# Two-layer hybrid encoder on one core: window keys and the first window queries loaded during the differential attention, into the memory of its even heads

## The chip, the cores and the metric

One NeuronCore of one Trainium2 chip runs the whole program. The metric is the device time of one execution in microseconds (us), the median over several runs; lower is better.

## The reference, cut to what matters

The program computes two encoder layers over 2048 tokens of width 1024. Each layer has three head groups that read the same input projection, then one gated output projection and a layer norm:

```python
for l in range(DEPTH):                       # 2 layers
    h = x @ w_in
    c_q, c_kv, k_r, dq, dk, dv, sq, sk, sv, gate = split(h)
    o = concatenate([
        mla_attention(...),                  # 6 heads, full attention
        diff_attention(...),                 # 4 heads, two softmax maps each, full attention
        swa_attention(sq, sk, sv, sink, rel_bias)])  # 6 query heads, 2 key heads, window +-128
    y = (o * silu(gate)) @ w_out
    x = layer_norm(ALPHA * x + y)
```

The part that the change is about is the last group. A block of 128 queries sees three blocks of 128 keys: scores = q k / 8 + bias (a band that also masks), a softmax with one more logit per head (the sink), times the values:

```python
sc = einsum('bnqgrd,bnkgd->bngrqk', q, kw) * scale + bias
m = maximum(max(sc), sink);  p = exp(sc - m);  p = p / (sum(p) + exp(sink - m))
o = einsum('bngrqk,bnkgd->bnqgrd', p, vw)
```

## The kernel before, in words

`build` (L57) runs each layer as five stages, one after the other: `input_projection` (L197), `latent_attention` (L950), `diff_attention` (L1353), `window_attention` (L1689) and `output_projection` (L1993). Each stage is a block of its own: five engines run their own instruction streams, ordered by semaphores written out by hand, and all engines meet at a barrier at the block's end. When a stage's context closes, `clear` (L113) clears its semaphores and all engines meet once more (L115). Memory that outlives a stage is in two groups. `carried` (L123) holds what passes from the projection to the first two attentions; it is released between `diff_attention` and `window_attention`, with a clear and a barrier of its own (L165). `early_output` (L1652) holds what the window attention prepares for the output projection; it is released at the layer's end, with the barrier at L1683.

**Differential attention.** Four heads of 16 query blocks are worked through in order, 64 units in all. The two head parities have separate operands: even heads use `carry["q_op"]`, `carry["k_op"]` (both in the tile `firsts`), `carry["v_op"]` (in `rows`) and `carry["band"]`; odd heads use `q_odd`, `k_odd` and `band_odd` in the first 8960 of the 12288 columns of the tile `weights`, and a value tile of their own. TensorE makes scores (L1442 and L1448), turns the probabilities (L1460) and multiplies them with the values (L1475). VectorE takes maxima (L1577), ScalarE exponentials (L1513), and GpSimd mixes the two maps (L1561 to L1570). The DMA queue of SyncE (SP) waits for the outputs of a head, stores them (L1409) and loads the head two further on (`load_diff_head`, L932).

**Window attention.** There are 16 query blocks `qb` of 6 heads; a unit is one block of one head. In SP's order, the stage loads the sinks (L1749) and the band of biases (L1750, one DMA of 1152 KB). Then come four chunks `c` of 512 tokens. Each has the queries' high and low parts (L1755, two DMAs), the keys' high parts twice and their low parts (L1760, L1762, three DMAs) and the values (L1764). After these come eight tiles of `w_out` (L1768), the gate (L1769) and two constants (L1772). Only then does SP come to the stores of the outputs (L1778) and, after the fourth block, to the load of `o_in` (L1784). The six DMAs of a chunk count up one semaphore `loaded[c]`.

TensorE first waits for `zeroed`, the memset of the lower half of the low keys by GpSimd (L1788). It runs two matmuls per unit (L1809, L1810) into a ring of five PSUM banks, turns the probabilities two blocks later (L1821) and multiplies them with the values three blocks later (L1833). VectorE starts with a wait for `consts` (sinks and band, L1954) and one small operation (L1955). Its main operation (L1920) adds the band and takes the minimum of a unit. ScalarE takes the exponential (L1866), GpSimd multiplies a block with its inverse sums (L1794). VectorE copies the block's output into `o_rows`, a ring of four (L1951), for which the store of four blocks ago must be done. The waits that the change moves are these:

```python
if h == 0 and (qb == 0 or (z - 1) * P % CH == 0):
    pe.wait_ge(loaded[(z - 1) * P // CH], LOADS)      # in scores(): all six DMAs of a chunk
...
pe.wait_ge(zeroed, 1)
for n in range(NB + 3):
```

**Output projection.** It has its own tiles `x_in` and `res` of two slots each, and uses `w_hi`, `w_lo`, `z_hi` and `o_in` of `early_output`.

## Time and profile before

| what | value |
|---|---|
| median of 3 runs (lowest, highest) | 4144.4 us (4141.1, 4144.46) |
| the profiled execution, own time | 4146.74 us |
| its span in the trace | 4144.9 us |
| TensorE matmul busy | 3791.2 us (91%) |
| VectorE, ScalarE, GpSimd busy | 2231.5 us (54%), 1659.1 us (40%), 2494.2 us (60%) |
| mean granted clock of TensorE | 0.973 of full |

The span runs from the first to the last recorded instruction; the execution's own time has 1.8 us more around it. Busy shares are means over five stages with different limits. The differential attention ends and the window attention begins at about 1712 to 1717 us in the first layer and at about 3780 to 3786 us in the second.

### The profile page before, as it was taken

To read this page: it belongs to the slowest core of one execution; us is meant where nothing else is said; L and a number is where in the kernel's file an instruction comes from. 1 tells how busy PE (TensorE), PEld (TensorE's weight loads), DVE (VectorE), ACT (ScalarE), POOL (GpSimd) and SP (SyncE) were. 2 spreads that over 40 slices of the span, in tenths; PEclk is the share of its full clock that TensorE was granted. 3 is DMA by queue.
4 is the path that set the end of the run, shared out by engine and by line. 5 is a ranking of instruction groups with operands and counts; after the bars stand their busy time and mean duration, and the time that the engine had idled before them with its cause. 6 is when DMAs were issued, how large, how long until landed. Compare 5 with 4: busy or idle time off the path is not lost. (4 is left out here: it accounts for less than half of the span.)

```text
span 4144.9 us, 51199 instructions
## 1 busy us (share of the span) xinstructions
PE 3791.2 (91%) x19002; PEld 2624.7 (63%) x19002; DVE 2231.5 (54%) x3655; ACT 1659.1 (40%) x2882; POOL 2494.2 (60%) x1393
## 2 busy tenths in 40 slices
PE   8999999999989999689989999999999899996898
PEld 8788774545546566457787887755555455664577
DVE  3012135555569999575530121356554799995754
ACT  3112114333358888561031121133333588884610
POOL 1221327877769999654512213177777699996555
PEclk9999999999999999899999999999999899998999
DMA  5333534233320220435353335312333201205353
GB/s 175 127 137 114 167 118 98 55 84 70 88 55 2 54 55 6 102 108 185 128 179 124 135 117 168 119 39 55 72 69 72 55 15 42 56 6 108 105 183 131
DMA packets 182238, 391.37 MB, mean 94 GB/s; under 512 B 18110, under 2 KB 99240, under 8 KB 171112
## 3 DMA queue, kind: packets, MB, share of 16 engines
q1 hardware_dynamic: 181128, 386.70, 33.2%
q8 instruction: 152, 2.49, 0.3%
q10 hardware_dynamic: 864, 1.41, 0.2%
q14 instruction: 94, 0.77, 0.1%
HBM read 254.88 MB, written 135.67 MB: 94 GB/s over the span
## 5 line engine op out<-in xcount | busy, mean ns | idle before, releaser
L1270 POOL TENSOR_TENSOR mla_sum_pool<-mla_sum_pool,mla_probs 128x1024 f32<-128x1024 f32 (+1 forms) x336 | 783.3, 2331 | 232.4 <-ACT mla_probs L1231 207.8
L1288 DVE TENSOR_REDUCE carry_row_max<-psum 128x1 f32<-128x512 f32 x688 | 473.3, 691 | 448.2 <-PE psum L1103 442.8
L1231 ACT ACTIVATE mla_probs<-psum 128x1024 f32<-128x1024 f32 x384 | 373.3, 1021 | 721.9 <-PE psum L1140 717.3
L1513 ACT ACTIVATE diff_probs<-psum,diff_shift 128x1024 f32<-128x1024 f32 x512 | 566.6, 1112 | 194.8 <-DVE diff_shift L1584 189.0
L1577 DVE TENSOR_REDUCE diff_row_max<-psum 128x1 f32<-128x1024 f32 x512 | 612.8, 1218 | 53.2 <-PE psum L1448 38.3
L1460 PE MATMUL psum<-ident,diff_probs 128*128 128x128 f32 x2048 | 329.9, 284 | 107.0 <-DVE diff_turned L1611 73.5
L615 PE MATMUL psum<-in_x_hi,in_w_hi 128*128 128x512 f32 x1024 | 405.1, 396 | 2.7 <-ACT in_mla_val L724 2.7
L615 PE MATMUL psum<-carry_firsts,in_w_hi 128*128 128x512 f32 x1024 | 405.9, 396 | 0.0
L615 PE MATMUL psum<-in_x_hi,in_w_lo 128*128 128x512 f32 x1024 | 402.4, 393 | 0.0
L1460 PEld LDWEIGHTS psum<-ident,diff_probs 128*128 128x128 f32 x2048 | 215.7, 141 | 285.5 <-issue 190.5
L1153 PE MATMUL psum<-mla_probs,mla_v_op 128*64 128x512 f32 x1536 | 373.2, 607 | 0.0
L1565 POOL TENSOR_TENSOR diff_probs<-diff_probs 128x1024 f32<-128x1024 f32 x128 | 304.0, 2375 | 22.8 <-ACT diff_probs L1520 4.6
L1570 POOL TENSOR_TENSOR diff_probs<-diff_probs 128x1024 f32<-128x1024 f32 x128 | 303.9, 2374 | 10.0
L510 POOL CAST in_w_hi<-in_w_raw 128x1024 fp32r<-128x1024 f32 x64 | 66.6, 1041 | 361.9 <-PE psum L615 361.9
L571 PE MATMUL psum<-carry_weights,in_x_hi 128*128 128x384 f32 x1024 | 267.6, 342 | 13.6 <-DVE carry_weights L851 13.5
L1125 PE MATMUL psum<-carry_weights 128*128 128x512 f32 x768 | 257.7, 417 | 5.4 <-PEq L115 3.6
L1567 POOL TENSOR_TENSOR diff_probs<-diff_probs,diff_ratio 128x1024 f32<-128x1024 f32 x128 | 242.8, 1897 | 0.0
L615 PEld LDWEIGHTS psum<-in_x_hi,in_w_hi 128*128 128x128 f32 x1024 | 195.0, 190 | 47.3 <-issue 4.0
L615 PEld LDWEIGHTS psum<-in_x_hi,in_w_lo 128*128 128x128 f32 x1024 | 194.8, 190 | 43.8
L615 PEld LDWEIGHTS psum<-carry_firsts,in_w_hi 128*128 128x128 f32 x1024 | 194.6, 190 | 41.9
L926 DVE TENSOR_TENSOR in_out<-psum,in_out 128x1024 fp32r<-128x1024 f32 x32 | 39.1, 1221 | 331.8 <-ACT in_out L810 331.7
L1794 POOL TENSOR_TENSOR win_probs<-win_probs,win_inv 128x384 f32<-128x384 f32 (+1 forms) x192 | 149.9, 816 | 112.5 <-DVE win_inv L1936 112.5
(206 smaller groups left out, 7389.0 us busy)
## 6 DMA issues: line engine op xcount, KB each, us to landing
in_w_raw<-in_w_in SPq DMA_DIRECT2D x64, 512.0 KB, 3.9
split_d<-in_out SPq DMA_DIRECT2D x64, 512.0 KB, 2.6
raw_d<-in_out SPq DMA_DIRECT2D x32, 512.0 KB, 2.6
mq_d<-in_out SPq DMA_DIRECT2D x48, 256.0 KB, 3.4
mk_d<-in_out SPq DMA_DIRECT2D x48, 256.0 KB, 4.0
carry_firsts<-split_d SPq DMA_DIRECT2D x48, 256.0 KB, 7.9
carry_weights<-split_d SPq DMA_DIRECT2D x48, 256.0 KB, 7.6
early_queries<-split_d SPq DMA_DIRECT2D x16, 768.0 KB, 19.8
```

Source lines behind the costliest of these rows:

```text
L571: last = nc.tensor.matmul(psum[:, bank, 0:GROUP], xt[:, k, at], w[:, k, :], start=(k == 0 and n == 0), stop=(k == KD - 1 and n == 2))
L615: last = nc.tensor.matmul(psum[:, tile_slot(g) + ch, :], w[:, s, k, :], xt[:, k, ch * CH:(ch + 1) * CH], start=(k == 0 and n == 0), stop=( ...
L1125: nc.tensor.matmul(psum[:, S0 + 2 * (s % 2) + a, :], k_[b][:, keys], q_[b][:, at], start=(m == 0), stop=False)
L1153: last = nc.tensor.matmul(psum[a * DV:(a + 1) * DV, PV, :], v_op[:, b, kb, :], probs[:, s % RING, a * CH:(a + 1) * CH], start=(kb == 0), s ...
L1231: nc.scalar.activation(probs[:, s % RING, :].rearrange("p (a n) -> p a n", n=CH), psum[:, S0 + 2 * (s % 2):S0 + 2 * (s % 2) + 2, :], ACT.E ...
L1270: nc.gpsimd.tensor_tensor(acc, start, probs[:, s % RING, mine], ALU.add).then_inc(pool_added, 1)
L1288: nc.vector.tensor_reduce(row_max[:, u % 2, qb, n:n + 1], psum[:, sweep_bank(g), :], AX.X, ALU.max).then_inc(maxed, 1)
L1460: last = nc.tensor.transpose(psum[:, TURN, k * P:(k + 1) * P], probs[:, n % DEEP, kb * P:(kb + 1) * P], ident[:, :])
L1513: nc.scalar.activation(dst[:, half * HALF:(half + 1) * HALF].rearrange("p (a n) -> p a n", n=CH), banks(n, m, half), ACT.Exp, bias=shift[: ...
L1565: nc.gpsimd.tensor_tensor(probs[:, n % DEEP, 0:HALF], probs[:, n % DEEP, 0:HALF], probs1[:, n % DEEP1, 0:HALF], ALU.add).then_inc(mixed, 1)
L1570: nc.gpsimd.tensor_tensor(probs[:, n % DEEP, HALF:SEQ], probs[:, n % DEEP, HALF:SEQ], third, ALU.add).then_inc(mixed, 1)
L1577: nc.vector.tensor_reduce(row_max[:, n % 2, m, half:half + 1], banks(n, m, half), AX.XY, ALU.max).then_inc(maxed, 1)
```

## The change

The release of `carried` moves from the boundary between differential and window attention to the layer's end. `early_output` takes `queries`, `keys`, `keys_lo`, `w_hi`, `w_lo`, `z_hi` and `o_in` out of the carried tiles `weights`, `firsts` and `rows`. In `diff_attention`, after the store of head 2, SP issues five more DMAs: all keys (three) and the queries of chunk 0 (two). GpSimd runs the memset of the low keys after its last mixing. In the window stage no key is loaded, and the band comes in two DMAs. The values have a semaphore of their own (`v_loaded`), which TensorE waits for ahead of the product with the values instead of ahead of the scores. Queries of chunks 1 to 3 are loaded after the values of their chunk. TensorE waits for a chunk's queries when it comes to the chunk's first block. `x_in` and `res` of the output projection are now parts of `w_raw`.

```diff
--- before.py
+++ after.py
@@ -93,10 +93,10 @@
                 diff_attention(shared, layer, carry, split_d, v_d, band_d, side_d, block_d, o_d, totals)
-            with ExitStack() as ahead:
-                early = early_output(shared, layer, ahead)
-                window_attention(shared, layer, early, sink, split_d, v_d, band_f_d, raw_d, w_out, subln, c_pairs, o_d)
-                output_projection(shared, layer, early, src, raw_d, o_d, totals, ln_g, ln_b, dst)
+                with ExitStack() as late:
+                    early = early_output(shared, layer, carry, late)
+                    window_attention(shared, layer, early, sink, split_d, v_d, band_f_d, raw_d, w_out, subln, c_pairs, o_d)
+                    output_projection(shared, layer, early, src, raw_d, o_d, totals, ln_g, ln_b, dst)
 def stage(shared, name):
@@ -132,8 +134,8 @@
     firsts = sb("firsts", [P, 4 * SEQ], F32R)
-    rows = sb("rows", [P, NB * DV])
-    pair = sb("pair", [P, 2, CH])
+    rows = sb("rows", [P, NB * DV + 2 * CH])
+    pair = rows[:, NB * DV:NB * DV + 2 * CH].rearrange("p (a n) -> p a n", a=2)
     ups = sb("ups", [P, 2 * MLA_HEADS * (NOPE + 2 * ROPE)], F32R)
@@ -147,8 +149,15 @@
         "q_op": maps(firsts, 0), "k_op": maps(firsts, 1),
-        "x_rows": rows[:, :], "v_op": rows[:, :].rearrange("p (b d) -> p b d", d=DV),
-        "rot_a": pair[:, 0, :], "rot_b": pair[:, 1, :], "o_out": pair[:, :, :],
+        "x_rows": rows[:, 0:NB * DV], "v_op": rows[:, 0:NB * DV].rearrange("p (b d) -> p b d", d=DV),
+        "o_in": rows[:, :].rearrange("p (k n) -> p k n", n=2 * P),
+        "rot_a": pair[:, 0, :], "rot_b": pair[:, 1, :], "o_out": pair,
+        "queries": weights[:, :].rearrange("p (c h n) -> p c h n", c=NCH, n=CH),
+        "keys": part(firsts, 0, 2 * SEQ).rearrange("p (h n) -> p h n", n=SEQ),
+        "keys_lo": part(firsts, 1, 2 * SEQ).rearrange("p (h n) -> p h n", n=SEQ),
+        "w_hi": weights[:, 0:KD * D].rearrange("p (k n) -> p k n", n=D),
+        "z_hi": weights[:, KD * D:KD * D + 4 * KD * P].rearrange("p (b k n) -> p b k n", b=2, n=2 * P),
+        "w_lo": firsts[:, :].rearrange("p (k n) -> p k n", n=D),
         "uq_hi": ups[:, :].rearrange("p (b n) -> p b n", b=2),
@@ -157,7 +166,7 @@
     names = ["loaded", "v_loaded", "lam_loaded", "o_stored0", "o_stored1", "a_loaded", "s_loaded", "m_loaded",
-             "rest_loaded", "ones_set", "swept", "maxed", "negated", "m_turned", "m_copied"]
+             "rest_loaded", "ones_set", "swept", "maxed", "negated", "m_turned", "m_copied", "keys_loaded", "q_loaded", "zeroed"]
     sems = {n: nc.alloc_semaphore(f"carry{layer}_{n}") for n in names}
@@ -1413,6 +1422,23 @@
                         load(h + 2)
+                    if h == H - 2:
+                        for part in range(2):
+                            rows = slice((T_SK - T_DQ) * P, (T_SK - T_DQ) * P + SWA_KV * SWA_DIM)
+                            src = split_d[part, rows, :].rearrange("(g d) n -> d g n", d=SWA_DIM)
+                            if part == 0:
+                                for r in range(2):
+                                    sp.dma_start(carry["keys"][r * SWA_DIM:(r + 1) * SWA_DIM].bitcast(F32), src
+                                                 ).then_inc(carry_sems["keys_loaded"], 16)
+                            else:
+                                sp.dma_start(carry["keys_lo"][0:SWA_DIM].bitcast(F32), src
+                                             ).then_inc(carry_sems["keys_loaded"], 16)
+                            rows = slice((T_SQ - T_DQ) * P, (T_SQ - T_DQ) * P + SWA_HEADS * SWA_DIM)
+                            sp.dma_start(carry["queries"][part * SWA_DIM:(part + 1) * SWA_DIM, NCH - 1].bitcast(F32),
+                                         split_d[part, rows, 0:CH].rearrange("(h d) n -> d h n", d=SWA_DIM)
+                                         ).then_inc(carry_sems["q_loaded"], 16)
                 for b in range(2):
@@ -1569,6 +1595,10 @@
                                             ).then_inc(mixed, 1)
+                pool.wait_ge(o_ready, (H - 1) * (NB // 2))
+                pool.wait_ge(mixed, 2 * UNITS)
+                nc.gpsimd.memset(carry["keys_lo"][SWA_DIM:P].bitcast(F32), 0.0).then_inc(carry_sems["zeroed"], 1)
             @block.vector
@@ -1649,8 +1679,7 @@
                         output((n - 5) // 2)
-def early_output(shared, layer, ahead):
+def early_output(shared, layer, carry, ahead):
@@ -1658,18 +1687,10 @@
     sb = lambda n, shape, dt=F32: ahead.enter_context(nc.sbuf_tensor(f"early{layer}_{n}", shape, dt))
-    queries = sb("queries", [P, SWA_HEADS * SEQ], F32R)
-    keys = sb("keys", [P, 2 * SWA_KV * SEQ], F32R)
-    early = {
-        "q_op": queries[:, :].rearrange("p (h n) -> p h n", n=SEQ),
-        "k_op": keys[:, 0:SWA_KV * SEQ].rearrange("p (h n) -> p h n", n=SEQ),
-        "k_lo": keys[:, SWA_KV * SEQ:2 * SWA_KV * SEQ].rearrange("p (h n) -> p h n", n=SEQ),
-        "w_hi": queries[:, 0:KD * D].rearrange("p (k n) -> p k n", n=D),
-        "z_hi": queries[:, KD * D:KD * D + 2 * KD * CO].rearrange("p (b k n) -> p b k n", b=2, n=CO),
-        "w_lo": keys[:, 0:KD * D].rearrange("p (k n) -> p k n", n=D),
+    early = {n: carry[0][n] for n in ("queries", "keys", "keys_lo", "w_hi", "w_lo", "z_hi", "o_in")}
+    early |= {
         "w_raw": sb("w_raw", [P, KD, D]),
         "gate": sb("gate", [P, KD, CO]),
-        "o_in": sb("o_in", [P, KD, CO]),
         "sq": sb("sq", [P, NT, CO]),
@@ -1683,7 +1704,7 @@
     ahead.callback(clear)
-    return early, sems
+    return early, carry[1] | sems
 def window_attention(shared, layer, early, sink, split_d, v_d, band_f_d, raw_d, w_out, subln, c_pairs, o_d):
@@ -1693,15 +1714,14 @@
     ctx, sb, sem, two = stage(shared, f"win{layer}")
-    SQ0, SK0 = (T_SQ - T_DQ) * P, (T_SK - T_DQ) * P
+    SQ0 = (T_SQ - T_DQ) * P
     O0 = (MLA_HEADS + DIFF_HEADS) * DV
     RING, TURN0, PV = 5, 5, 7
-    LOADS = 16 * 6
     H = SWA_HEADS
...
     early, shared_sems = early
-    q_op, k_op, k_lo, o_rows = (early[n] for n in ("q_op", "k_op", "k_lo", "o_rows"))
+    queries, k_op, k_lo, o_rows = (early[n] for n in ("queries", "keys", "keys_lo", "o_rows"))
     w_raw, w_hi, w_lo, gate, o_in, z_hi = (early[n] for n in ("w_raw", "w_hi", "w_lo", "gate", "o_in", "z_hi"))
@@ -1719,14 +1739,20 @@
         inv = sb("inv", [P, 2, H])
-        loaded = [sem(f"loaded{c}") for c in range(NCH)]
-        consts, zeroed, negated, scored, topped, exped, gapped, sink_exped = (
-            sem(n) for n in ("consts", "zeroed", "negated", "scored", "topped", "exped", "gapped", "sink_exped"))
+        q_loaded = [shared_sems["q_loaded"]] + [sem(f"q_loaded{c}") for c in range(1, NCH)]
+        v_loaded = [sem(f"v_loaded{c}") for c in range(NCH)]
+        consts, negated, scored, topped, exped, gapped, sink_exped = (
+            sem(n) for n in ("consts", "negated", "scored", "topped", "exped", "gapped", "sink_exped"))
         denoms, inverted, scaled, turn_done, pv_done, o_ready = (
...
             sem(n) for n in ("w_cast", "w_cut", "part_gated", "part_hi", "sq_ready"))
+        def q_op(h, qb):
+            at = qb * P % CH
+            return queries[:, (qb * P // CH - 1) % NCH, h, at:at + P]
         window = lambda qb: (max(qb - 1, 0), min(qb + 2, NB))
@@ -1747,23 +1773,19 @@
                 sp.dma_start(sinks[:, :], sink[layer:layer + 1, :].partition_broadcast(P)).then_inc(consts, 16)
-                sp.dma_start(band[:, :, :], band_f_d.rearrange("h p n -> p h n")).then_inc(consts, 16)
+                for a in range(0, H, GRP):
+                    sp.dma_start(band[:, a:a + GRP, :], band_f_d[a:a + GRP].rearrange("h p n -> p h n")).then_inc(consts, 16)
                 for c in range(NCH):
                     at = slice(c * CH, (c + 1) * CH)
-                    for part in range(2):
-                        src = split_d[part, SQ0:SQ0 + H * SWA_DIM, at].rearrange("(h d) n -> d h n", d=SWA_DIM)
-                        sp.dma_start(q_op[part * SWA_DIM:(part + 1) * SWA_DIM, :, at].bitcast(F32), src
-                                     ).then_inc(loaded[c], 16)
-                    keys = [split_d[part, SK0:SK0 + SWA_KV * SWA_DIM, at].rearrange("(g d) n -> d g n", d=SWA_DIM)
-                            for part in range(2)]
-                    for r in range(2):
-                        sp.dma_start(k_op[r * SWA_DIM:(r + 1) * SWA_DIM, :, at].bitcast(F32), keys[0]
-                                     ).then_inc(loaded[c], 16)
-                    sp.dma_start(k_lo[0:SWA_DIM, :, at].bitcast(F32), keys[1]).then_inc(loaded[c], 16)
                     blocks = slice(c * CH // P, (c + 1) * CH // P)
...
                                  v_d[MLA_HEADS + DIFF_HEADS:V_HEADS, :, blocks, :].rearrange("g p b d -> p g b d")
-                                 ).then_inc(loaded[c], 16)
+                                 ).then_inc(v_loaded[c], 16)
+                    if c:
+                        for part in range(2):
+                            src = split_d[part, SQ0:SQ0 + H * SWA_DIM, at].rearrange("(h d) n -> d h n", d=SWA_DIM)
+                            sp.dma_start(queries[part * SWA_DIM:(part + 1) * SWA_DIM, c - 1].bitcast(F32), src
+                                         ).then_inc(q_loaded[c], 16)
                 for k in range(KD):
@@ -1785,7 +1807,6 @@
             def _(pool):
-                nc.gpsimd.memset(k_lo[SWA_DIM:P, :, :].bitcast(F32), 0.0).then_inc(zeroed, 1)
                 for qb in range(NB):
@@ -1799,15 +1820,15 @@
                     w = (z - a) * P
-                    keys, at = slice(a * P, z * P), slice(qb * P, (qb + 1) * P)
-                    if h == 0 and (qb == 0 or (z - 1) * P % CH == 0):
-                        pe.wait_ge(loaded[(z - 1) * P // CH], LOADS)
+                    keys = slice(a * P, z * P)
+                    if h == 0 and qb * P % CH == 0:
+                        pe.wait_ge(q_loaded[qb * P // CH], 32)
                     if u >= RING:
...
                     dst = psum[:, u % RING, 0:w]
-                    nc.tensor.matmul(dst, q_op[:, h, at], k_op[:, h // GRP, keys], start=True, stop=False)
-                    nc.tensor.matmul(dst, q_op[:, h, at], k_lo[:, h // GRP, keys], start=False, stop=True
+                    nc.tensor.matmul(dst, q_op(h, qb), k_op[:, h // GRP, keys], start=True, stop=False)
+                    nc.tensor.matmul(dst, q_op(h, qb), k_lo[:, h // GRP, keys], start=False, stop=True
                                      ).then_inc(scored, 1)
@@ -1826,6 +1847,8 @@
                         pe.wait_ge(o_ready, qb)
+                    if qb == 0 or (z - 1) * P % CH == 0:
+                        pe.wait_ge(v_loaded[(z - 1) * P // CH], 16)
                     for b in range(2):
@@ -1843,7 +1866,8 @@
                                          early["pairs"][:, DV - 1:DV + 1], start=True, stop=True)
-                pe.wait_ge(zeroed, 1)
+                pe.wait_ge(shared_sems["zeroed"], 1)
+                pe.wait_ge(shared_sems["keys_loaded"], 16 * 3)
                 for n in range(NB + 3):
@@ -1951,7 +1975,7 @@
                         "p (h n) -> p h n", n=P)).then_inc(o_ready, 1)
-                dve.wait_ge(consts, 32)
+                dve.wait_ge(consts, 48)
                 nc.vector.tensor_scalar(neg_sinks[:, :], sinks[:, :], -1.0, None, ALU.mult).then_inc(negated, 1)
@@ -2017,8 +2041,8 @@
         b_row = sb("b_row", [P, D])
-        x_in = sb("x_in", [P, 2, D])
-        res = sb("res", [P, 2, D])
+        x_in, res = early["w_raw"][:, 0:2, :], early["w_raw"][:, 2:4, :]
         stats = sb("stats", [P, 2, 2, 6])
```

## Rows read from the trace of the kernel before

**Rows 1.** Waits, whole span: engine, line, releaser, total us, times, longest.

```profile
PE psum L1809 <- DMA win_v_op<-v_d: 51.1, 3, 25.6
```

**Rows 2.** Timeline, first layer: start us, us, engine, line, operation, [idle before].

```profile
1702.83 2.35 POOL L1570 TENSOR_TENSOR diff_probs<-diff_probs 128x1024 f32<-128x1024 f32 x1
...
1717.56 3.51 POOL L1788 MEMSET early_keys<- 64x4096 f32 x1 [12.38 <-POOLq L165]
...
1717.96 0.43 SPq L1750 DMA_DIRECT2D win_band<-band_f_d  x1
...
1724.25 0.17 DVE L1955 TENSOR_SCALAR win_neg_sinks<-win_sinks 128x6 f32<-128x6 f32 x1 [12.38 <-DMA win_band<-band_f_d]
...
1736.13 0.55 PE L1809 MATMUL psum<-early_keys,early_queries 128*128 128x256 f32 x1 [25.13 <-DMA win_v_op<-v_d]
...
1737.06 0.49 DVE L1920 CUSTOM_DVE_ANT_0 psum<-psum,win_band,win_neg_sinks 128x256 f32<-128x256 f32 x1 [12.63 <-PE psum L1810]
```

**Rows 3.** Timeline, second layer's boundary, VectorE.

```profile
3792.92 0.17 DVE L1955 TENSOR_SCALAR win_neg_sinks<-win_sinks 128x6 f32<-128x6 f32 x1 [12.70 <-DMA win_band<-band_f_d]
...
3805.88 0.49 DVE L1920 CUSTOM_DVE_ANT_0 psum<-psum,win_band,win_neg_sinks 128x256 f32<-128x256 f32 x1 [12.79 <-PE psum L1810]
```

**Rows 4.** SP's part in two barriers: ns, start of first and last.

```profile
L115 SPq EVENT_SEMAPHORE  x1: 17/17/17, 1717.0 to 1717.0; - x1
...
L165 SPq EVENT_SEMAPHORE  x2: 17/17/17, 1717.5 to 3785.8; - x2
```

**Rows 5.** First queries after the band; DMA issues: count, KB, us to landing.

```profile
L1755 SPq DMA_DIRECT2D early_queries<-split_d x2: 648/739/830, 1718.4 to 1719.1; - x2
...
DMA to landing us min/median/max: 9.4/10.8/12.3
...
o_d<-early_o_rows SPq DMA_DIRECT2D x32, 96.0 KB, 2.3
...
early_o_in<-o_d SPq DMA_DIRECT2D x2, 1024.0 KB, 6.4
...
win_band<-band_f_d SPq DMA_DIRECT2D x1, 1152.0 KB, 6.3
```

**Rows 6.** Stretches: busy of PE, PEld, DVE, ACT, POOL, clock, DMA share, GB/s.

```profile
1724.00:1737.00 13.00, 0.87 (x4) 0.90 (x5) 0.17 (x1) 0.00 (x0) 0.00 (x0) 0.50 1.08 225
1742.00:1750.00 8.00, 6.01 (x38) 4.70 (x40) 7.66 (x28) 7.38 (x26) 7.21 (x11) 1.00 1.08 230
1770.00:1780.00 10.00, 9.24 (x58) 6.12 (x60) 8.12 (x28) 7.30 (x24) 5.98 (x8) 1.00 1.02 405
1790.00:1810.00 20.00, 17.91 (x114) 12.58 (x113) 16.26 (x54) 13.66 (x44) 12.39 (x16) 1.00 0.20 55
```

**Rows 7.** Timeline of SP's queue, first layer: the first stores of window outputs.

```profile
1777.48 6.52 SPq L1778 DMA_DIRECT2D o_d<-early_o_rows  x8
```

**Rows 8.** Timeline of VectorE: copies of block outputs into the ring, both layers.

```profile
1768.69 0.56 DVE L1951 COPY early_o_rows<-psum 128x384 f32<-128x384 f32 x1
...
1776.15 0.55 DVE L1951 COPY early_o_rows<-psum 128x384 f32<-128x384 f32 x1
...
1785.58 0.56 DVE L1951 COPY early_o_rows<-psum 128x384 f32<-128x384 f32 x1 [1.80 <-DMA o_d<-early_o_rows]
...
1792.64 0.55 DVE L1951 COPY early_o_rows<-psum 128x384 f32<-128x384 f32 x1
...
3845.32 0.55 DVE L1951 COPY early_o_rows<-psum 128x384 f32<-128x384 f32 x1
...
3862.30 0.55 DVE L1951 COPY early_o_rows<-psum 128x384 f32<-128x384 f32 x1
```

**Rows 9.** Stretches of the differential attention, columns as in rows 6.

```profile
1346.00:1366.00 20.00, 18.61 (x120) 12.13 (x119) 18.27 (x31) 16.00 (x31) 19.43 (x10) 1.00 0.98 210
1596.00:1616.00 20.00, 18.68 (x120) 12.20 (x118) 18.31 (x30) 16.01 (x29) 19.41 (x11) 1.00 0.13 27
```

**Rows 10.** Timeline of SP's queue from 1590 to 1715 us.

```profile
1596.13 116.22 SPq L1409 DMA_DIRECT2D o_d<-diff_o_head  x2
```

## The prediction

> **What bounds the kernel now.** I read the list of waits of the whole span first. It shows one wait of TensorE on a transfer that matters: the first scores of the window attention stand for some 25 us in each layer until chunk 0 is in [rows 1]. The transfer named is the values of chunk 0, since it came last; all six count up one semaphore.
>
> The timeline of the first layer's boundary shows the order. GpSimd ends its last mixing at 1705.2, SP issues the band at 1717.96, VectorE has it at 1724.25 after a wait of 12.38 us, the first matmul comes only at 1736.13, and VectorE's first minimum at 1737.06 [rows 2]. In the second layer the last two are 3792.92 and 3805.88 [rows 3]. So between band and first minimum 12.8 and 13.0 us pass in which only chunk 0 is awaited. The stretches then show TensorE busy 17.91 of 20 us in the middle of the stage [rows 6], so what is lost at its start is not regained.
>
> **The change part by part.**
>
> *Keys and first queries earlier.* SP issues five DMAs after the store of head 2, at 1596; its next work is the store of head 3, 116 us later [rows 10], so nothing is queued behind them. By their shapes they carry three times 1024 KB of keys (64 x 2 x 2048 values of 4 bytes) and twice 768 KB of queries (64 x 6 x 512), 4608 KB or 4.7 MB; at the 230 GB/s at which such transfers run now [rows 6] that is 20.5 us, so they land before 1620, some 90 us before use. What it costs the attention they run beside: in 20 us in which two head loads took 0.98 of the DMA engines, TensorE was busy 18.61 and VectorE 18.27 us; in 20 us with 0.13 it was 18.68 and 18.31 [rows 9]. The difference over a stretch is under 0.1 us. Zero, with 0.1 us as the other bound.
>
> The Trainium skill (SBUF — State Buffer, Who interferes with whom) says that a DMA never contends with a compute engine; the trace agrees.
>
> *The memset.* It takes 3.51 us on GpSimd [rows 2]. Placed after the last mixing it runs from 1705.2 to 1708.7, while the stage goes on until SP's last store at 1711.9 [rows 10]; cost zero, 3.5 us if that cover were gone.
>
> *A barrier moved.* A clear with its barrier takes 0.5 us (SP's part at 1717.0 and at 1717.5) [rows 4]; I take 0.55. It goes from this boundary to the layer's end, where it is on the path as well. Sum zero, but it lets the window stage start 0.55 earlier.
>
> *The start of the window stage.* TensorE finds keys and queries in memory and fills its ring of five banks at once. Next late is the band, which VectorE needs: 6.3 us from issue to landing [rows 5]. It now comes as two DMAs, the second issued one issue time (0.43 us [rows 2]) later. The same 1152 KB have to move, so the second may land between 0 and 0.43 us later than the one did; I take 0.2. The first minimum follows VectorE's small operation by about 0.25 us (0.17 of it the operation). Layer one: 1724.25 - 0.55 + 0.2 + 0.25 = 1724.15 instead of 1737.06, 12.9 us. Layer two: 3792.92 - 0.55 + 0.2 + 0.25 = 3792.8 instead of 3805.88, 13.1 us. Less the barrier at the layer's end, 12.35 and 12.5.
>
> Bounds for the band: it now has values and the next queries behind it rather than the first queries. The nearest transfer with no bulk load beside it, `o_in`, needed 6.4 us for 1024 KB; the first queries, issued right behind the band, needed 9.4 [rows 5]. From below: 2.3 us, the landing of a small store [rows 5], and 1.18 MB at 405 GB/s, the highest rate of the stage [rows 6], make 5.2. I take 6.3, since the band remains first in its queue and `o_in` is its nearest row, and keep 5.2 to 9.4.
>
> By the Trainium skill (SBUF — State Buffer, The DMA setup-cost knee) a transfer over 128 partitions takes about 2 us plus its bytes at 436 GB/s; an estimate by that page is 4.7 us for the band. The trace's 6.3 us disagrees, though a half-partition load ran beside it.
>
> *The clock.* TensorE's granted clock is 0.50 (1.2 GHz) when it starts now, after 25 us of standing, and is back at 1.00 (2.4 GHz) in the stretch from 1742 [rows 6]. Afterwards it will work on five units, stand for some 6 us until the first exponential, and start again; likewise at 0.50. The next six units are paced by VectorE and ScalarE, so a slow TensorE costs zero to 1 us per layer. I take zero.
>
> *The later chunks.* Queries of chunk 1 must be there for block 4, some 20 us after the first minimum, about 1745. Ahead of them and with them move band, two chunks of values (256 KB each) and 1536 KB: 3.3 MB, 14 us at 230 GB/s, so 1732. No new wait.
>
> *The stores.* SP comes to its first output store only at 1777.48, behind all loads [rows 7]. VectorE's copy of block 4 needs that store done and is late: copies come every 7.46 us, but from 1776.15 to 1792.64 two take 16.49 instead of 14.92, and in the second layer 16.98 [rows 8]. That is 1.57 and 2.06 us lost. With 4.7 MB less to move, SP is there 20.5 us earlier, plus the 0.55: 1756.4. The store then lands some 8.1 us later, as from 1777.48 to 1785.58 now [rows 7, 8]: 1764.5. Block 4's copy is wanted at 1776.15 + 7.46 - 12.9 = 1770.7. Both losses go; kept, they would be worth 3.6 us.
>
> *Edits at nothing.* `x_in` and `res` inside `w_raw` are first written after the barrier at which `w_raw` is finished with. `q_op` only changes addresses. The memory of queries and keys is taken over by the split weights in the same order as now.
>
> **Sum.** 12.35 + 12.5 + 1.57 + 2.06 = 28.5 us. The profiled execution took 4146.7 us (span 4144.9, 1.8 around it), which gives 4118.2. It lies 2.3 us above the median of 4144.4; from the median the sum gives 4115.9. I say 4116.
>
> **The rivals.**
>
> *The band comes late.* Were it at 9.4 us, each layer would lose 3.1: 4122. With the store stalls staying too (3.6): 4126. For it: values and queries follow closely. Against it: it is first in the queue. Chance 0.09, and 0.06 for the stalls or a wait on chunk 1 alone (4119 to 4123).
>
> *The band comes early.* If the queries loaded beside it, over 64 partitions each, were what made it 6.3, it lands at 5.2 us, 1.1 us sooner per layer: 4114. The page SBUF — State Buffer of the Trainium skill points this way. Chance 0.08.
>
> *No effect.* Some other thing issued inside the stage still holds the first scores, such as the memset or chunk 0. It would be 4144, plus nothing. The diff leaves only carried semaphores ahead of the first unit, all of them reached before the stage; chance 0.03.
>
> *Slower: the clock does not come back.* TensorE starts, stands, and starts again, waiting on the ring of five. If its bursts are too thin, the clock stays at 0.50 into the steady part, where the engine is busy 17.91 of 20 us [rows 6], so a block of 7.46 us holds 6.7 us of work, and half the clock adds up to 6.7 us. The gain of 14.25 us per layer is used up after 2.1 such blocks; after four it would be 4116 + 2 x 4 x 6.7 = 4170. Against it: between 1742 and 1750 TensorE was busy only 6.01 of 8 us and yet had 1.00. Chance 0.04.
>
> The rule behind it is in the Trainium skill (TensorE: Matmul & The Clock Gate, Why this matters for your kernels), which warns of standing between bursts of matmuls. By that rule the short fill of five units ahead of the stand is of no use to the clock.
>
> **How the numbers follow.** A measurement of this kernel can tell about 0.2%, 8.3 us, from no change. The forecast, a gain of 26 to 31 us, has 0.70; band late 0.09; stalls or chunk 1 0.06; band early 0.08; no effect 0.03; clock 0.04. Faster by over 0.2%: 0.70 + 0.09 + 0.06 + 0.08 = 0.93; within: 0.03; slower: 0.04. The range takes in the early band less 3 us, the scatter of the runs of before (4111) and the late band with both stalls (4126).
>
> **What would show it.** In the timeline after, the first matmul of the window stage within 1 us of the stage's start, VectorE's first minimum about 7 us after the stage's start instead of 20, and no wait of TensorE on a transfer at the first scores. The copies of output blocks at an even 7.46 us through block 4. Stretches after 1596 with the DMA share near 1 for some 20 us, and TensorE's busy time in them unchanged. The memset ended before the last output of the differential attention. Wrong would be a new wait of TensorE on `queries` at block 4, 8 or 12, a clock of 0.50 later than 10 us after the first minimum, or a last head longer than the 116 us of now.

## The result, and the profile after

The changed kernel took 4110.3 us in the median (4106.5 to 4115.5, 4 executions) against 4143.1 us (4141.1 to 4144.5, 4 executions): a ratio of 0.9916, 95% interval 0.9903 to 0.993, or 33 us less (29 to 40). Measured again (experiment 1), beside 15 executions of the kernel before, it was 4112.5 against 4146.5 us, ratio 0.9919 (0.9906 to 0.9931). Forecast were 28.5 us less, 4116, with a range of 4111 to 4126. The direction was right; the time fell just under the range, 5.7 us under the value forecast. The changed kernel's profile is of its fastest execution, so the two profiles lie 40.3 us apart and not 33.

| profiled execution | before | after |
|---|---|---|
| own time, us | 4146.74 | 4106.46 |
| span, us | 4144.9 | 4104.7 |
| mean granted clock of TensorE | 0.973 | 0.979 |

The list of waits of the whole span has no wait of TensorE on a transfer at the window attention's scores any more [rows 1]. What it has at the start of the stage is this (engine, line, releaser, total, times, longest):

```profile
PEld psum L1830 <- ACT win_probs L1890: 25.7, 27, 5.6
...
DVE win_neg_sinks L1979 <- DMA win_band<-band_f_d: 23.6, 2, 11.8
```

Timeline of the first layer's boundary after, to be read beside [rows 2]:

```profile
1705.33 3.52 POOL L1601 MEMSET carry_firsts<- 64x4096 f32 x1
...
1711.93 0.48 SPq L1418 DMA_DIRECT2D o_d<-diff_o_head  x1
1717.17 0.35 SPq L1775 DMA_DIRECT2D win_sinks<-in_sink  x1
...
1717.36 0.55 PE L1830 MATMUL psum<-carry_firsts,carry_weights 128*128 128x256 f32 x1 [6.34 <-PEq L115]
...
1717.56 0.96 SPq L1777 DMA_DIRECT2D win_band<-band_f_d  x2
...
1723.65 0.17 DVE L1979 TENSOR_SCALAR win_neg_sinks<-win_sinks 128x6 f32<-128x6 f32 x1 [11.75 <-DMA win_band<-band_f_d]
...
1723.86 0.49 DVE L1944 CUSTOM_DVE_ANT_0 psum<-psum,win_band,win_neg_sinks 128x256 f32<-128x256 f32 x1
...
1725.06 0.58 PE L1830 MATMUL psum<-carry_firsts,carry_weights 128*128 128x256 f32 x1 [5.22 <-ACT win_probs L1890]
```

The first matmul stands 0.2 us behind the stage's first DMA issue; the first minimum is at 1723.86, forecast was 1724.15, and 1737.06 before. In between only the band is awaited. The memset is over at 1708.85, ahead of the stage's end. In the second layer the stage starts at 3761.74 (3785.34 before), and the first minimum is 6.9 us behind that instead of 20.5 [rows 3]:

```profile
3768.39 0.17 DVE L1979 TENSOR_SCALAR win_neg_sinks<-win_sinks 128x6 f32<-128x6 f32 x1 [11.85 <-DMA win_band<-band_f_d]
3768.60 0.49 DVE L1944 CUSTOM_DVE_ANT_0 psum<-psum,win_band,win_neg_sinks 128x256 f32<-128x256 f32 x1
```

Stretches behind the first minimum in the first layer (length, busy and count of PE, PEld, DVE, ACT, POOL, then clock, DMA share, GB/s): the clock is at 0.50 for the first 5 us and back at its upper level, 1.00, almost at once in the next 5.

```profile
1724.00:1729.00 5.00, 3.94 (x13) 3.94 (x14) 4.65 (x20) 3.87 (x16) 1.03 (x2) 0.50 1.06 243
1729.00:1734.00 5.00, 3.59 (x25) 2.97 (x24) 4.68 (x19) 4.40 (x17) 4.21 (x8) 0.98 1.08 218
```

Timelines of SP's first output stores and of VectorE's copies into the ring, beside [rows 7, 8]:

```profile
1756.97 7.82 SPq L1800 DMA_DIRECT2D o_d<-early_o_rows  x8
...
1762.98 0.55 DVE L1975 COPY early_o_rows<-psum 128x384 f32<-128x384 f32 x1
1770.45 0.55 DVE L1975 COPY early_o_rows<-psum 128x384 f32<-128x384 f32 x1
1777.92 0.55 DVE L1975 COPY early_o_rows<-psum 128x384 f32<-128x384 f32 x1
```

SP arrives at 1756.97 (forecast 1756.4), and the copies keep their 7.47 us through block 4, which is the one at 1770.45.

Stretches, with the same columns: the same 20 us of the differential attention as in [rows 9], now with the five DMAs beside it.

```profile
1596.00:1616.00 20.00, 18.69 (x120) 12.27 (x118) 18.31 (x29) 16.02 (x29) 19.41 (x11) 1.00 0.97 205
```

TensorE and VectorE are busy as long as with a DMA share of 0.13 (18.68 and 18.31 us [rows 9]). That term was zero, as taken.

**Stage by stage.** The rows of SP's part in the barrier at a stage's end give the lengths, in us and good to 0.1:

| stage | before, layer 1 | after | before, layer 2 | after |
|---|---|---|---|---|
| input projection | 611.5 | 610.9 | 611.0 | 606.8 |
| latent attention | 577.9 | 578.5 | 569.5 | 568.2 |
| differential attention | 527.6 | 527.7 | 529.7 | 527.5 |
| window attention | 149.3 | 134.8 | 150.7 | 134.6 |
| output projection | 208.8 | 207.3 | 208.2 | 207.4 |

The window stages give 14.5 and 16.1 us. Forecast for them, with the barrier not yet taken off, were 14.5 and 15.1. The output projections give 1.5 and 0.8. The rest, 7.7 us, lies in the second layer's first three stages, although the barrier that was moved to the layer's end adds 0.5 us to the first of them (the next stage's first DMA issue comes 1.0 us behind the barrier instead of 0.5). The change does not edit the work of the first two, and the same edited attention shows nothing in layer one. The stretches of these stages show a different clock. First before, then after, the second layer's window stage and its input projection:

```profile
3785.30:3936.00 150.70, 108.63 (x660) 72.43 (x660) 102.72 (x313) 88.54 (x265) 78.47 (x97) 0.91 0.57 141
...
2217.00:2227.00 10.00, 8.16 (x29) 6.14 (x29) 1.97 (x3) 2.10 (x4) 5.67 (x4) 0.83 0.82 249
2500.00:2520.00 20.00, 18.19 (x64) 13.26 (x64) 4.05 (x6) 3.78 (x7) 5.90 (x4) 0.83 0.63 191
```

```profile
3761.70:3896.30 134.60, 108.25 (x660) 74.09 (x660) 102.62 (x313) 88.58 (x265) 74.97 (x96) 0.94 0.48 123
...
2201.00:2211.00 10.00, 8.18 (x35) 5.86 (x34) 2.39 (x4) 2.10 (x4) 4.36 (x4) 1.00 0.86 254
2484.00:2504.00 20.00, 18.20 (x76) 13.56 (x76) 4.05 (x6) 4.21 (x8) 6.18 (x5) 1.00 0.62 191
```

The second and third row of each fence lie equally far behind the start of the input projection, which is 16 us earlier after. TensorE is busy alike (8.16 and 8.18 us, 18.19 and 18.20 us), but before it had a part of each at the lower level (0.50) and got through 29 and 64 matmuls where it later got through 35 and 76.

### The profile page after: what moved, and what is told of

Its sections match the earlier page's. It is cut to its first block and busy times, and to the rows that moved or that the text cites. A ratio compares the mean times of both kernels' runs of the same rounds, so it can differ in the third digit from the quotient of the medians.

```text
span 4104.7 us, 51191 instructions
## 1 busy us (share of the span) xinstructions
PE 3779.6 (92%) x19002; PEld 2621.1 (64%) x19002; DVE 2231.6 (54%) x3655; ACT 1659.1 (40%) x2882; POOL 2494.2 (61%) x1393
```

## The experiments

Theory A: the edited stages give what the sum says, and the rest is the clock. Theory B: the change makes unedited stages faster in themselves, by its memory layout or its transfers. Experiments 5 to 9 and 12 were executed once each, so there the lengths of stages count and not the totals. Lines of code that are left out of a cut are marked by `...`.

**1. The changed kernel again** (no edit).

> The changed kernel again, timed in five rounds. Theory A (the change's own work is worth 28 to 30 us, and what goes beyond it is when TensorE's granted clock falls to 0.50 in stages that were not edited): the times scatter over more than the 3 us of the kernel before, the median stays 30 to 34 us under it, and executions with a higher mean clock are shorter. In the profile the two window stages are again 134.6 to 134.8 us long. Theory B (the memory layout or the transfers of the change make the second layer's input projection and attentions faster in themselves): those stages keep the lengths 606.8, 568.2 and 527.5 us whatever the clock.

It took 4112.5 us in the median (4106.6 to 4120.2), 34 us under the kernel before. The window stages were 134.7 and 134.4 us. With the same code the first layer's differential attention took 529.9 us, against 527.7 in the first profile, and the second layer's again 529.6 against 527.5. The first 20 us of the first layer's, in the first profile and in this one:

```profile
1189.40:1209.40 20.00, 14.49 (x36) 9.58 (x37) 14.19 (x23) 10.02 (x18) 5.82 (x4) 0.59 0.98 207
```

```profile
1190.60:1210.60 20.00, 14.64 (x35) 9.62 (x36) 13.68 (x22) 10.02 (x18) 5.27 (x4) 0.50 0.97 206
```

So a stage has more than one length with the same instructions. Of the three lengths that theory B called fixed, 606.8, 568.2 and 527.5 us, one stayed (606.7) and two did not (569.5 and 529.6). The time follows the clock from one execution to the next as well. Of the 15 of the kernel before, the six at a mean clock of 0.971 took 4146.7 to 4151.6 us, the five at 0.973 took 4142.4 to 4143.8. Of the five here the one at 0.978 took 4106.6, the one at 0.974 took 4120.2.

**2 and 3. A pause ahead of the second layer**, in the changed kernel and in the kernel before.

```diff
+                if layer:
+                    pause(shared, 1024)
...
+                nc.gpsimd.memset(idle[:, :], 0.0).then_inc(sem("idled"), 1)
```

> The changed kernel with a pause of all engines ahead of the second layer's input projection: one GpSimd memset of 128x1024 (about 0.9 us) with the barriers of a block, about 1.9 us in all. Theory A: only the moments move at which the engines stand and start again, but the time at a clock of 0.50 in the second layer changes by several us, so the total differs from the changed kernel by something else than 1.9 us, up to 8 us either way. Theory B: plus 1.9 us, stages of the second layer as long as in the changed kernel.

> The kernel before with the same pause of 1.9 us ahead of the second layer. Theory A: the second layer's input projection, latent and differential attention (611.0, 569.5 and 529.7 us before) change with the clock alone and may come down to the lengths of the changed kernel (606.8, 568.2, 527.5) without any edit to their work, so the total may even fall, by up to 6 us. Theory B: the three stages keep their lengths and the total rises by 1.9 us.

The pause is one GpSimd memset in a block of its own. It took 2.6 and 2.1 us, more than the 1.9 expected. The totals rose by 4.0 us (to 4116.5) and 3.0 us (to 4149.4), less than equal executions lie apart, so they tell A and B not apart; the fall of up to 6 us that A allowed for the kernel before did not come. In the changed kernel the input projection behind the pause took 611.2 us instead of 606.7. But the one of the first layer, ahead of the pause, took 606.7 instead of 611.4 at a clock of 1.00 instead of 0.99. In the kernel before the three stages behind the pause took 611.5, 570.8 and 527.6 us: one of them came down, the input projection did not. So a shift alone gives no reliable gain or loss.

The first layer's input projection of experiments 1 and 2 is the same code at the same time, ahead of any edit. Two stretches of it, first with a length of 611.4 us (experiment 1), then with 606.7 (experiment 2):

```profile
428.00:432.00 4.00, 2.86 (x13) 1.63 (x11) 1.51 (x3) 1.26 (x3) 0.00 (x0) 1.00 0.91 264
432.00:442.00 10.00, 9.33 (x28) 7.19 (x29) 1.16 (x2) 1.12 (x2) 5.89 (x4) 0.66 0.65 180
```

```profile
428.00:432.00 4.00, 2.85 (x12) 1.69 (x11) 1.79 (x3) 0.98 (x2) 0.00 (x0) 1.00 0.91 272
432.00:442.00 10.00, 9.33 (x42) 7.45 (x41) 0.87 (x2) 1.12 (x2) 5.96 (x4) 1.00 0.65 182
```

TensorE did the same up to 432 us; then the clock fell in one execution and not in the other, and in the same 9.33 busy us it got through 28 matmuls or through 42. Over this whole stage the trace has 4.6 us at the lower level for 606.7 us (experiment 2), 11.5 for 609.1 (experiment 8), 15.1 for 611.4 (experiment 1) and 18.4 for 613.2 (experiment 10), the same instructions each time: about half a microsecond for each one at the lower level.

Theory B can also be asked of all profiles. The six stages in front of the two window stages add up to 3427.2 us in the first profile before and to 3428.0, 3423.8 and 3429.5 us in those of experiments 3, 8 and 9, which start from the kernel before. They add up to 3419.7 us in the first profile after and to 3426.2 to 3430.1 us in five more of the changed kernel (experiments 1, 2, 5, 6 and 12). So the 7.7 us belong to one execution and not to the change, as theory A has it; B is not borne out. What decides in which execution the clock falls stays open.

**4. The band early as well.**

```diff
+        "band_rest": rows[:, 8 * P:14 * P].rearrange("p (h n) -> p h n", h=2),
+        "sinks": rows[:, 14 * P:14 * P + SWA_HEADS],
...
+        "band_lead": ups[:, 0:12 * P].rearrange("p (h n) -> p h n", h=4),
...
+                        for d_, s_ in ((carry["sinks"][:, :], sink[layer:layer + 1, :].partition_broadcast(P)),
+                                       (carry["band_lead"].bitcast(F32), bands[:, 0:4, :]),
+                                       (carry["band_rest"][:, :, :], bands[:, 4:6, :])):
+                            sp.dma_start(d_, s_).then_inc(carry_sems["b_loaded"], 16)
...
-                sp.dma_start(sinks[:, :], sink[layer:layer + 1, :].partition_broadcast(P)).then_inc(consts, 16)
-                for a in range(0, H, GRP):
-                    sp.dma_start(band[:, a:a + GRP, :], band_f_d[a:a + GRP].rearrange("h p n -> p h n")).then_inc(consts, 16)
```

The three new DMAs stand in the differential attention, after the store of head 2; the lines taken out stood at the start of the window stage.

> The changed kernel with sinks and band also loaded after the store of head 2, into the carried tiles of band and values that are free by then, so that no load of the window stage stands ahead of its first unit. Theory A: VectorE's first minimum comes 0.9 us after the stage's start instead of 6.7, each window stage is 5.7 us shorter (129 us), the total 11 us less than the changed kernel, give or take 4 us of clock. Rival: another start cost takes its place (a cold TensorE in the first blocks, code that is fetched, values of chunk 0 that come late for the first product), and a stage gains less than 3 us.

The window stages took 129.2 and 128.9 us, 5.6 and 5.7 less than with the change, as expected (5.7). The median was 4103.6 us, ratio 0.9897 (0.9883 to 0.991) to the kernel before. The total is 9 us under the changed kernel's on the same chip; the edited stages say 11. Its own profile had the input projection of the second layer at 611.6 us, again the longer length. Timeline of the first layer's boundary:

```profile
1720.89 0.17 DVE L1985 TENSOR_SCALAR win_neg_sinks<-carry_rows 128x6 f32<-128x6 f32 x1 [5.31 <-PEq L115]
...
1721.04 0.55 PE L1836 MATMUL psum<-carry_firsts,carry_weights 128*128 128x256 f32 x1 [6.34 <-PEq L115]
...
1721.97 0.49 DVE L1950 CUSTOM_DVE_ANT_0 psum<-psum,carry_ups,win_neg_sinks 128x256 f32<-128x256 f32 x1 [0.91 <-PE psum L1837]
```

The first minimum now waits 0.91 us for the first matmuls and for nothing else. This is the fastest version tried; experiment 10 adds to it and cannot be told from it. It needs no new memory: `o_in` gets a tile of its own in the place of the window stage's band.

**5. The band in one DMA.**

```diff
-                for a in range(0, H, GRP):
-                    sp.dma_start(band[:, a:a + GRP, :], band_f_d[a:a + GRP].rearrange("h p n -> p h n")).then_inc(consts, 16)
+                sp.dma_start(band[:, :, :], band_f_d.rearrange("h p n -> p h n")).then_inc(consts, 16)
```

> The changed kernel with the band in one DMA of 1152 KB instead of two of 576 KB. My sum took 0.2 us for the split. Expected: VectorE's first operation 5.9 to 6.4 us after the band's issue against 6.1 us after the first half's issue in the changed kernel, so within 0.3 us. If the split matters, over 0.5 us later.

```profile
1720.78 0.43 SPq L1776 DMA_DIRECT2D win_band<-band_f_d  x1
...
1726.74 0.17 DVE L1978 TENSOR_SCALAR win_neg_sinks<-win_sinks 128x6 f32<-128x6 f32 x1 [11.63 <-DMA win_band<-band_f_d]
```

From the band's issue to VectorE's first operation 5.96 us pass, against 6.09 with two DMAs; the stages took 134.6 and 134.3 us. The split costs 0.1 us or nothing.

**6. The memset back in the window stage.**

```diff
-                pool.wait_ge(o_ready, (H - 1) * (NB // 2))
-                pool.wait_ge(mixed, 2 * UNITS)
-                nc.gpsimd.memset(carry["keys_lo"][SWA_DIM:P].bitcast(F32), 0.0).then_inc(carry_sems["zeroed"], 1)
...
+                nc.gpsimd.memset(k_lo[SWA_DIM:P, :, :].bitcast(F32), 0.0).then_inc(shared_sems["zeroed"], 1)
```

> The changed kernel with the memset of the low keys back at the start of the window stage. TensorE's first matmul then comes 3.5 us later, at 3.6 us after the stage's start, but the first minimum waits for the band until 6.5 us. Expected: window stage as long as in the changed kernel within 0.3 us. Rival: plus 3.5 us per layer.

The stages took 134.9 and 134.7 us. TensorE started 3.6 us behind the memset's start, and the band still came last:

```profile
1724.64 0.58 PE L1828 MATMUL psum<-carry_firsts,carry_weights 128*128 128x256 f32 x1 [9.73 <-POOL carry_firsts L1807]
...
1727.50 0.17 DVE L1977 TENSOR_SCALAR win_neg_sinks<-win_sinks 128x6 f32<-128x6 f32 x1 [11.70 <-DMA win_band<-band_f_d]
```

So moving the memset bought nothing here. In experiment 4, where the band no longer hides it, it should matter; that was not tried.

**7. The queries of chunk 0 late, the keys early.**

```diff
-                            sp.dma_start(carry["queries"][part * SWA_DIM:(part + 1) * SWA_DIM, NCH - 1].bitcast(F32),
-                                         split_d[part, rows, 0:CH].rearrange("(h d) n -> d h n", d=SWA_DIM)
-                                         ).then_inc(carry_sems["q_loaded"], 16)
...
-                    if c:
+                    if True:
```

> The changed kernel with keys early but the queries of chunk 0 loaded in the window stage, right behind band and values of chunk 0. Expected: they land 9 to 11 us after their issue, so TensorE's first matmul comes at about 12 us after the stage's start and the first minimum at about 12.5 instead of 6.7: plus 5 to 6.5 us per window stage. Most of the gain of the change would then come from the keys' bytes, the rest from the queries.

The stages took 144.5 and 143.8 us: 9.7 and 9.2 more than with the change, where 5 to 6.5 were expected. Waits of the stretch from 1711 to 1850 us, and the timeline of the first queries and the first matmul:

```profile
PE psum L1826 <- DMA carry_weights<-split_d: 21.6, 1, 21.6
```

```profile
1721.14 1.52 SPq L1783 DMA_DIRECT2D carry_weights<-split_d  x2
...
1734.67 0.55 PE L1826 MATMUL psum<-carry_firsts,carry_weights 128*128 128x256 f32 x1 [21.61 <-DMA carry_weights<-split_d]
```

The two DMAs of 768 KB had landed 13.5 us after the issue of the first. I had gone by the 9.4 us of one of them; the pair's second needed 12.3 in the same rows [rows 5]. I had also expected most of the gain to come from the keys' bytes. It is the other way round: leaving the queries of chunk 0 late costs 9.2 to 9.7 of the 15 us, though they are only a third of the bytes.

**8. In the kernel before, `w_out` and the gate behind the first stores.**

```diff
-                for k in range(KD):
-                    sp.dma_start(w_raw[:, k, :], w_out[layer, k * P:(k + 1) * P, :]).then_inc(w_loaded, 16)
...
+                        for k in range(KD):
+                            sp.dma_start(w_raw[:, k, :], w_out[layer, k * P:(k + 1) * P, :]).then_inc(w_loaded, 16)
```

The gate and the two constants move with them, from ahead of the first store to behind the load of `o_in`, after the fourth block.

> The kernel before, with w_out, gate and constants issued after the stores of the first four blocks. It isolates the term of the stores: the copies of block outputs should come every 7.46 us through block 4, each window stage 1.6 to 2.1 us shorter (147.2 to 148.9 us instead of 149.3 and 150.7), all else as before. Rival: w_out lands too late for its first cast and the stage grows.

The stages took 147.7 and 148.1 us, 1.6 and 2.5 less than before, and the copies came evenly:

```profile
1769.65 0.55 DVE L1951 COPY early_o_rows<-psum 128x384 f32<-128x384 f32 x1
1777.11 0.55 DVE L1951 COPY early_o_rows<-psum 128x384 f32<-128x384 f32 x1
1784.59 0.55 DVE L1951 COPY early_o_rows<-psum 128x384 f32<-128x384 f32 x1
```

The term of the stores (1.57 and 2.06 us) is real and does not need the rest of the change.

**9. In the kernel before, the wait for the values split off.**

```diff
-    LOADS = 16 * 6
+    LOADS = 16 * 5
...
-                                 ).then_inc(loaded[c], 16)
+                                 ).then_inc(v_loaded[c], 16)
...
+                    if qb == 0 or (z - 1) * P % CH == 0:
+                        pe.wait_ge(v_loaded[(z - 1) * P // CH], 16)
```

> The kernel before with the semaphore of a chunk split: the scores wait for queries and keys alone (five DMAs), the product with the values waits for the values (one). It asks what of the gain comes from the wait on the values, which is what the list of waits names. Expected: the values are one small transfer behind, so the first matmul comes 0 to 0.7 us earlier and a window stage stays within 1 us of 149.3 and 150.7 us. Rival: the values are what is late, and a stage loses several us.

The stages took 150.8 and 151.9 us, 1.5 and 1.2 more, where at most 1 us either way was expected. The first matmul did come sooner, 18.1 us behind the stage's start instead of 19.1, but SP's queue is as long as before, so block 4's copy waited longer for its store:

```profile
1778.99 0.55 DVE L1954 COPY early_o_rows<-psum 128x384 f32<-128x384 f32 x1
1789.21 0.56 DVE L1954 COPY early_o_rows<-psum 128x384 f32<-128x384 f32 x1 [2.61 <-DMA o_d<-early_o_rows]
1797.91 0.55 DVE L1954 COPY early_o_rows<-psum 128x384 f32<-128x384 f32 x1
```

Two copies took 18.92 us instead of 14.92, 4.0 lost where the kernel before lost 1.57: 2.4 more at the store against 1.0 gained at the start, which is the 1.5 by which the stage grew. The values, which the list names [rows 1], were only about 1 us behind the last of the keys; taking that wait away alone gains nothing. An earlier start counts only if the bytes leave the queue too.

**10 and 11. TensorE kept at work over the boundary**, on top of experiment 4, and experiment 4 again beside it. The 32 added transposes write the PSUM bank of the turned probabilities (`TURN`) behind its last use, and their result is not read.

```diff
+                for k in range(32):
+                    nc.tensor.transpose(psum[:, TURN, k % 4 * P:(k % 4 + 1) * P], ident[:, :], ident[:, :])
```

> The kernel of e4_band_early with 32 more transposes of the identity on TensorE at the end of the differential attention (their result is not used), in the time in which SP's last store lands. It prices the low clock at the start of the window stage, which my prediction took at zero: 13 us at 0.50 in each window stage of e4_band_early. Expected if that is right within its bound of 1 us: the clock is 1.00 from the stage's start or falls later, and a stage is 0 to 1 us shorter than 129 us. Rival: the low clock is dear there and a stage gains 2 to 4 us. The total then comes 0 to 8 us under e4_band_early's.

> The kernel of e4_band_early again, beside e10_warm on the same chip: 129.0 us for each window stage, and 8 to 12 us under the median of the changed kernel, 42 us under that of the kernel before.

The medians were 4105.4 and 4108.6 us, the ratios to the kernel before 0.9898 (0.9881 to 0.9915) and 0.9907 (0.9892 to 0.9921): no difference can be told. Experiment 4's version is 40.5 us under the kernel before here, near the 42 expected; its distance to the changed kernel was not measured again on this chip. The stages took 128.9 and 128.6 us with the transposes, 129.2 and 128.9 without. The first 20 us of the first layer's window stage, with and without:

```profile
1722.70:1742.70 20.00, 16.84 (x96) 13.65 (x96) 18.36 (x69) 16.25 (x58) 12.99 (x18) 0.91 0.98 201
```

```profile
1721.10:1741.10 20.00, 17.16 (x94) 14.22 (x95) 18.13 (x66) 16.21 (x57) 12.99 (x18) 0.87 0.97 204
```

With the transposes the clock was 1.00 at the first matmul but did not stay there:

```profile
1722.70:1724.60 1.90, 1.42 (x10) 1.25 (x10) 1.14 (x6) 0.38 (x2) 0.00 (x0) 1.00 0.30 103
1724.60:1728.00 3.40, 3.17 (x10) 3.17 (x11) 3.05 (x14) 3.13 (x15) 0.26 (x1) 0.50 0.90 236
```

So this experiment took away 1.9 of the 5.3 us at the lower level, for 0.3 us of the stage; it does not show what all of them cost. The profiles of the changed kernel add to it: in experiment 5 the second window stage had 18.3 us at the lower level and took 134.3 us, in the others about 15 for 134.4 to 134.7. Nothing contradicts the bound of 0 to 1 us at the stage's start.

**12. Memory of its own for `x_in`.**

```diff
-        x_in, res = early["w_raw"][:, 0:2, :], early["w_raw"][:, 2:4, :]
+        x_in = sb("x_in", [P, 2, D])
+        res = early["w_raw"][:, 2:4, :]
```

> The changed kernel with a tile of its own for x_in in the output projection instead of a part of w_raw. It asks whether the memory layout is behind the 1 us by which the output projections are shorter after the change (207.4 against 208.8 and 208.2 us). Theory A (clock: 16.2 us at 0.50 in the stage after, 17.1 to 17.7 before): 207.2 to 207.8 us where the low time is about 16 us. Rival (layout): 208.2 to 208.8 us at that low time.

The output projections took 207.5 and 207.5 us, as with the change. The first 30 us of this stage in layer one, before and with this edit:

```profile
1866.30:1896.30 30.00, 26.32 (x105) 21.32 (x106) 15.17 (x20) 3.59 (x4) 9.22 (x6) 0.84 0.63 211
```

```profile
1854.50:1884.50 30.00, 26.20 (x108) 21.43 (x109) 15.17 (x20) 3.59 (x4) 10.09 (x6) 0.87 0.63 211
```

So the layout of `x_in` is not behind the 0.8 to 1.5 us. `res` had no room for a tile of its own and was not tried, but other profiles settle it. Experiment 4, with both inside `w_raw`, had a clock of 0.84 there and took 208.4 us. Experiment 3, with the old tiles, took 207.4 us in the first layer, ahead of its pause. So either layout shows either length, and the length goes with the clock of the stage's first 25 us.

## Why the prediction was right or wrong, point by point

- *Keys and first queries earlier, at no cost beside the attention.* Right: busy times unchanged at a DMA share of 0.97. The last of the five landed at 1623.5, not before 1620, still over 90 us before use.
- *The memset at zero.* Right, and there is a second reason: experiment 6 shows that the band would have hidden it in the old place too.
- *The start of the window stage, 12.9 and 13.1 us.* Right in its mechanism and a little small: from the stage's start to the first minimum 20.1 became 6.8 us in the first layer and 20.5 became 6.9 in the second, 13.3 and 13.7 less. The band took 6.09 us from its first issue, forecast 6.3 and 0.2 for the split.
- *A barrier moved.* Right: 0.5 us left the boundary and came back at the layer's end.
- *No new wait on chunk 1.* Right: the list of waits has none.
- *The stores, 1.57 and 2.06 us.* Right; experiment 8 shows them alone, experiment 9 shows what happens when the start moves and the queue does not.
- *The clock, "I take zero", and the output projection among the "Edits at nothing".* This is the step that failed. The prediction priced the clock at the start of the window stage alone and put it at nothing in every other stage, without a reason. At the start of the window stage zero to 1 us fits what was seen (experiment 10). The output projections, forecast to change by nothing, gave 1.5 and 0.8 us, and over the profiles about 2 us for the pair (208.8, 208.2, 207.4 and 209.1 us in those of the kernel before without and with a pause, against 207.2 to 207.8 in the changed kernel's), with the clock of their first 25 us. The second layer's first three stages gave 7.7 us in the profiled pair, by the clock of that execution. Over the same profiles the window stages give 30 us (149.3, 150.7, 148.9 and 149.5 against 134.3 to 134.9), where the sum had 29.6. With 2 for the output projections and less 1 for the two moved barriers that makes 31, against 28.5. The medians give 33 and 34, with intervals that hold 31.
- *The 5.7 us between 4116 and 4110.3.* The median of the kernel before was 1.3 us lower than the one I started from, about 2.5 us are the stages' 31 less the sum's 28.5, and about 2 us stay open.
- *The range.* Its low end was an early band less 3 us. An allowance for the clock in all other stages was missing. Identical executions of the changed kernel lie 14 us apart on one chip (4106.6 to 4120.2), those of the kernel before 9 us on one (4142.4 to 4151.6) and 16 us on another (4135.9 to 4151.9); the three runs shown at first spanned 3.4 us and I took that for the scatter. With such a scatter it is chance whether the time lands 0.7 us below the range or inside it. What stays open is whether the last 2 to 3 us beyond the named stages are an effect of the change or chance.
- *The rivals.* Band late, band early, stalls that stay, no effect, and a clock that stays low: none of them came. The band needed 6.09 us though the next queries were now issued 2.4 us behind it and not 0.5, so it came no earlier by more than 0.2. The clock was back at 1.00 within 6 us of the first minimum.

## What to carry to other kernels

When a stage begins with a wait on loads, ask for each load what stands behind it in the same queue. Moving the bytes to an earlier stage with an idle queue gained the start and the stores; splitting the wait alone gained nothing. A wait list names the last of several loads that end close together. Give the range of a forecast the scatter of the clock over the whole program: here equal executions lay up to 16 us apart, and the first pair of profiles showed 7.7 us that were not the change's, in stages whose work is unedited or the same.

## What the runs showed that I had not expected

The same program shows stages of 606.7 or 611.4 us and of 527.5 or 529.9 us. In the input projection TensorE did the same before 432 us (2.86 and 2.85 of 4 us busy) and then had the clock at 0.66 in one execution and at 1.00 in the other, so its falls there cannot be read from the work alone. The place recurs all the same: in 24 of the 28 input projections that were profiled the clock falls 432 to 435 us behind the stage's start. The two DMAs of 768 KB for the queries, over 64 partitions each, are slow as a pair: 13.5 us from issue to use, behind the band and one chunk of values.
